# Differential attention: two softmaxes weighed on VectorE, or weighed and added on TensorE by diagonal matrices while they are turned

**Trace summary.** The page is one execution under the profiler, slowest core; times in us unless marked ns, Lnnn a source line. Parts: engine busy times, 40 slices in busy tenths (PEclk is TensorE's granted clock), DMA queues, the critical chain, the costliest instruction groups (busy, mean ns, idle before and its releaser), DMA issues. The chain is left out here.

```text
span 3403.8 us, 34541 instructions
## 1 busy us (share of the span) xinstructions
PE 2827.2 (83%) x13244; PEld 2260.4 (66%) x13244; DVE 1657.7 (49%) x2448; ACT 1023.7 (30%) x1512; POOL 409.5 (12%) x285
## 2 busy tenths in 40 slices
PE   7995666889899999699866568999989635789997
PEld 4675666667778887478756555777768425568775
DVE  4653444454456633543533434676442533367654
ACT  4642111333433223342411122222232331332222
POOL 4542121100000000000011113000120000210002
PEclk9997888989999999899878778999999755899998
DMA  5221000233123232222000001222323000112231
GB/s 170 99 93 63 1 1 1 93 102 100 38 89 104 93 92 82 68 81 87 26 6 1 1 0 50 81 93 85 107 93 96 25 1 1 44 56 90 90 106 56
DMA packets 81339, 217.99 MB, mean 64 GB/s; under 512 B 13149, under 2 KB 29805, under 8 KB 80115
## 3 DMA queue, kind: packets, MB, share of 16 engines
q1 hardware_dynamic: 76704, 202.42, 18.7%
q10 hardware_dynamic: 4472, 13.35, 1.1%
HBM read 211.51 MB, written 9.48 MB: 65 GB/s over the span
## 5 line engine op out<-in xcount | busy, mean ns | idle before, releaser
L230 DVE TENSOR_TENSOR w_low<-w_raw,w_high 128x1024 fp32r<-128x1024 f32 (+2 forms) x338 | 409.6, 1213 | 888.9 <-ACT w_high L220 888.8
L291 PE MATMUL bank<-x_high,w_high 128*128 128x512 f32 x1840 | 746.4, 406 | 63.5 <-DVE x_low L481 37.4
L292 PE MATMUL bank<-x_low,w_high 128*128 128x512 f32 x1840 | 732.9, 398 | 0.0
L293 PE MATMUL bank<-x_high,w_low 128*128 128x512 f32 x1840 | 731.8, 398 | 0.0
L220 ACT ACTIVATE w_high<-w_raw 128x1024 fp32r<-128x1024 f32 (+2 forms) x380 | 386.3, 1019 | 631.8 <-PE bank L293 510.3
L291 PEld LDWEIGHTS bank<-x_high,w_high 128*128 128x128 f32 x1840 | 349.1, 190 | 179.5 <-issue 62.7
L292 PEld LDWEIGHTS bank<-x_low,w_high 128*128 128x128 f32 x1840 | 349.2, 190 | 87.6 <-issue 5.8
L293 PEld LDWEIGHTS bank<-x_high,w_low 128*128 128x128 f32 x1840 | 348.7, 189 | 84.3
L291 PE MATMUL bank<-f_high,w_high 128*128 128x512 f32 x528 | 208.9, 396 | 0.9 <-DVE w_low L230 0.9
L293 PE MATMUL bank<-f_high,w_low 128*128 128x512 f32 x528 | 209.3, 396 | 0.0
L292 PE MATMUL bank<-f_low,w_high 128*128 128x512 f32 x528 | 208.9, 396 | 0.0
(11 more groups left out here) (529 smaller groups left out, 4371.2 us busy)
## 6 DMA issues: line engine op xcount, KB each, us to landing
w_raw<-in_ffn_in_dram SPq DMA_DIRECT2D x132, 512.0 KB, 3.5
w_raw<-in_ffn_out_dram SPq DMA_DIRECT2D x48, 512.0 KB, 3.5
w_raw<-in_gdn_in_dram SPq DMA_DIRECT2D x24, 512.0 KB, 3.5
w_raw<-in_mix_in_dram SPq DMA_DIRECT2D x22, 512.0 KB, 3.6
w_raw<-in_ffn_out_dram SPq DMA_DIRECT2D x24, 384.0 KB, 3.1
w_raw<-in_swa_qk_dram SPq DMA_DIRECT2D x12, 512.0 KB, 3.5
bias_rows<-bias_row ACTq DMA_DIRECT2D x4, 1280.0 KB, 15.3
w_raw<-in_mix_gate_a_dram SPq DMA_DIRECT2D x8, 512.0 KB, 3.4
```

What stands on the lines that cost most here:

```text
L230: (on or self.nc.vector).tensor_tensor(self.low[c % SPLIT][:, 0:w], self.raw[c % RAW][:, 0:w], self.high[c % SPLIT][:, 0:w].bitcast(F32), ...
L291: nc.tensor.matmul(out, wh, high[:, k, :], start=k == 0, stop=False)
L292: nc.tensor.matmul(out, wh, low[:, k, :], start=False, stop=False)
L293: last = nc.tensor.matmul(out, wl, high[:, k, :], start=False, stop=k == depth - 1)
```

**Starting point.**

| what | value |
|---|---|
| median of 3 runs | 3406.5 us (3406.25 to 3407.82) |
| time of the profiled execution | 3405.57 us |
| span of the profiled execution, first to last instruction | 3403.8 us |
| mean granted TensorE clock over the span | 0.902 of full speed |
| TensorE busy | 2827.2 us (83%) |
| VectorE busy | 1657.7 us (49%) |
| differential attention stage | about 2661.9 to 2731.2 us, 69.3 us (2% of the span) |

**Computes.**

```python
def diff_attention(q, k, v, lam, rel_bias):
    ...
        s = jnp.einsum('bhcqd,bhckd->bhcqk', q_blk, kt).astype(jnp.float32) * dh ** -0.5
        s = jnp.where(dist >= 0, s + bias[None, :, None], -jnp.inf)
        p = jax.nn.softmax(s, axis=-1)
        attn = p[:, :, 0] - lam * p[:, :, 1]
        return jnp.einsum('bhqk,bhkv->bhqv', attn.astype(v.dtype), vt)
```

**Patch.** The weighing passes of `weigh` go away for items with two softmaxes. VectorE instead writes two 128 by 128 diagonal matrices from the identity: `F[par][:, 0]` holds the reciprocals of the first sums on its diagonal, `F[par][:, 1]` the reciprocals of the second sums times minus `lam`. `turn` no longer transposes the weighed block: for each block of 128 keys it multiplies the unweighed exponentials of set 0 by the first diagonal and those of set 1 by the second, and adds both in PSUM. The product with a diagonal matrix turns and weighs at once. Minus `lam` is computed once, in the first `weigh`. Items with one softmax are left as they were, though the two small tensors are allocated in their stages too.

```diff
@@ attention @@
         tot = mem("tot", P, 2, 2)
+        F = [mem(f"factors{i}", P, 2, P) for i in range(2)]
+        minus_lam = mem("minus_lam", P, 1)
         N = len(items)
@@ turn @@
                 for j in range(len(it["values"])):
-                    last = nc.tensor.transpose(PS[4 + j // 4][:, (j % 4) * P:(j % 4 + 1) * P],
-                                               L[par][:, j * P:(j + 1) * P], C["ident"][:])
+                    out = PS[4 + j // 4][:, (j % 4) * P:(j % 4 + 1) * P]
+                    if len(it["softmaxes"]) == 1:
+                        last = nc.tensor.transpose(out, L[par][:, j * P:(j + 1) * P], C["ident"][:])
+                    else:
+                        second = it["softmaxes"][1][0]
+                        nc.tensor.matmul(out, L[par][:, j * P:(j + 1) * P], F[par][:, 0, :], start=True, stop=False)
+                        last = nc.tensor.matmul(out, L[par][:, second + j * P:second + (j + 1) * P], F[par][:, 1, :],
+                                                start=False, stop=True)
                 last.then_inc(turned, 1)
@@ weigh @@
                 if more:
-                    c, d = more[0]
-                    steps(nc.vector.tensor_scalar(L[par][:, c:d], L[par][:, c:d], tot[:, par, 1:2], C["lam"][:, 0:1],
-                                                  ALU.mult, ALU.mult))
-                    steps.wait()
-                    nc.vector.scalar_tensor_tensor(L[par][:, a:b], L[par][:, a:b], tot[:, par, 0:1], L[par][:, c:d],
-                                                   ALU.mult, ALU.subtract).then_inc(probs_ready, 1)
+                    if t == 0:
+                        steps.one(nc.vector.tensor_scalar(minus_lam[:], C["lam"][:], -1.0, None, ALU.mult))
+                    steps.one(nc.vector.tensor_scalar(F[par][:, 0, :], C["ident"][:], tot[:, par, 0:1], None, ALU.mult))
+                    nc.vector.tensor_scalar(F[par][:, 1, :], C["ident"][:], tot[:, par, 1:2], minus_lam[:, 0:1],
+                                            ALU.mult, ALU.mult).then_inc(probs_ready, 1)
```

**Forecast.** The prediction took VectorE's weighing and TensorE's turn, end to end, as the bound. Added turn instructions less 5.6 us saved gave +10.0 to +16.5 us by clock, middle +13: 3405.57 + 13 = 3418.6, plus 0.93 for the median, 3419.5 us; range 3411 to 3425.

**Effect.** New time over old: 1.0044, so close to no change.

| | before | after |
|---|---|---|
| median, 6 runs each | 3406.5 us (3404.5 to 3407.8) | 3421.4 us (3416.8 to 3426.6) |
| ratio, 95% interval | | 1.0044 (1.0031 to 1.0057) |
| profiled execution | 3405.57 us | 3426.6 us |
| span | 3403.8 us | 3424.8 us |
| stage, first score to end of the last output | 69.2 us | 82.4 us |

The change is slower by 0.44%. A second set of runs gave 1.0041 (1.0028 to 1.0053). The medians lie 14.9 and 12.4 us above those of the kernel before.

What follows compares the result with a forecast made beforehand.

Steps and rivals of the forecast that it cites:

- The closed ring: Differential attention's stage: VectorE's weighing and TensorE's turn run end to end, with VectorE's logits waiting 14 times, 12.5 us.
- Where it shows: VectorE's logits: their wait for the turn should rise from 12.5 to about 31 us, the stage ending 13 us later.
- VectorE's saving, 5.6 us: VectorE's weighing: 15.9 us of passes go; 5.5, 4.6 and 0.2 us of new instructions come.
- Two passes for one: TensorE's turn: 80 float32 products show as 160 instructions where 40 transposes stood, 120 more.
- The price between 112 and 213 ns: TensorE's turn: an added instruction costs 112 ns at 2.4 GHz, 213 at 1.2; the 120 cost 13.4 to 25.6 us.
- the rival of the high clock: Clock stays at 2.4 GHz through the stage: +7.8 us, about +3 with cheaper old work; mostly or wholly high, chance 0.15.
- The clock's rhythm: TensorE in the stage: the rise to 2.4 GHz should come about one item earlier, during the 4-block turn; +13 us.
- the case of +16.5 us: Clock rises at the end of the 4-block turn, so only the 1-block turn gains, 1.6 us.
- The rival of the idle gap: Gap ahead of the 4-block turn (0.86 us) stays or grows, rise no earlier: +16.5 to +18.1 us; rhythm kept or worse, 0.17.
- the middle of two cases: Clock rising at the start of the 4-block turn, +10.0 us, or at its end, +16.5 us; +13 us was taken.
- Transposes and the clock: By the page's rule, replacing the turn's transposes would lift the clock more than assumed, towards the time of 3409.5 us.
- The chances: Whole kernel: slower by over 0.2% 0.82, within 0.2% 0.16, faster 0.02; left over 0.02, taken as slower.

Runs made afterwards that it cites:

- the two kernels with fewer idle products: Changed kernel and kernel before, each with 1 to 3 unread TensorE products ahead of most or all turns: 1.0016, stage 72.6 us; 0.9993, stage 64.5 us.
- idle products beside it: Kernel before, with GpSimd scaling set 1 and unread TensorE products (0, 0, 2, 1) ahead of turns of 1 to 4 blocks: 3396.8 us, 0.9973.
- with GpSimd: Kernel before, with reciprocals taken earlier and GpSimd scaling set 1 in place of VectorE's first weighing pass: 3405.8 us, 0.9992, stage 62.8 us.
- products only: Kernel before, weighing kept, each block's transpose replaced by two float32 products with the identity: 3426.3 us, 1.0052, stage 86.7 us.
- matrices only: Changed kernel with its diagonal matrices written but unread and the turn kept as 40 transposes: 3401.2 us, 0.9976, stage 63.0 us.

**Why the prediction was right, and where it was not.**

The time forecast was 3419.5 us, the median 3421.4; the forecast of the stage, +13 us, was measured as 13.3 and 13.4.

- *The closed ring.* Shown from both sides: the shorter weighing alone takes 6.1 us out of the stage, the longer turn alone puts 17.5 us in, and VectorE waits 14 times in each.
- *Where it shows.* VectorE's wait for the turn had been forecast at 31 us and was 28.2: no logits wait behind the last two turns, and 2.7 us of the stage's growth lie in the tail.
- *VectorE's saving, 5.6 us.* Busy time fell by 5.7 us; the two new forms took 286 and 346 ns where 288 and 346 were written, minus lam 153 ns.
- *Two passes for one.* 160 instructions, 80 on each line, and the 4-block turn at 1.2 GHz is 16 passes in VectorE's wait of 3.94 us.
- *The price between 112 and 213 ns.* The stage with 2.4 GHz nearly throughout was 72.6 us, +3.4 us; the rival of the high clock had been worked out at +3. Its two parts were right as well: 13.4 - 5.6 = 7.8 us for the change at 2.4 GHz, measured as 72.6 - 64.5 = 8.1 us between the two kernels with fewer idle products, and 3.2 + 1.5 = 4.7 us for cheaper old work, measured as 69.2 - 64.5 = 4.7 us. So the bound of that case was right, and the clock made the other 10 us.
- *The clock's rhythm: the step that failed, inside a right sum.* The prediction had the rise come during the 4-block turn in every head. In the first profile of the changed kernel, in the second and third head, it came at that turn's end, as in the case of +16.5 us. What brought the sum down to 13.3 us lay at the two ends, which the prediction had not worked out. In the first head the clock had risen before the 2-block turn, which the prediction had at 1.2 GHz, and again before the 4-block turn: VectorE's four waits grew by 0.74, 0.10, 1.51 and 0.93 us (1 to 4 blocks), 3.3 us together, where that case has 30 x 213 ns less 0.4 us, 6.0 us. In the last head the clock rose during the 4-block turn, and the last products with the values, 3.19 us before, took 1.2 us less:

```profile
2749.76 2.01 PE L652 MATMUL bank<-probs_turned,diff_v 128*128 128x128 f32 x14
```

  From the end of the last 3-block item's weighing to the end of the stage it took 6.35 us before and 8.92 after, 2.6 us more, where that case has 21 x 213 ns less 0.7 us of weighing, 3.8 us. The turns between were 0.7 us dearer than in that case. 16.5 - 2.7 - 1.2 + 0.7 = 13.3 us. The forecast of +13 was thus right in size and partly right by chance: it took the middle of two cases, and the heads lay at either side of it.
- *The rival of the idle gap.* It was right for the second and third head, though not for the reason given: TensorE's gap ahead of the 4-block turn closed to 0.20 us (0.86 before), and the clock still did not rise before the turn was over.
- *Transposes and the clock.* The Trainium skill's page TensorE: Matmul & The Clock Gate (Part 4: PE-mode transpose) has it that transposes do not count for the clock as products do. The runs don't bear it out: with 160 transposes in place of 160 product passes the clock in the stage was 0.87 and not below 0.77, and with the same matrices written but only 40 transposes it was 0.70. On the rule that a transpose should be issued as one (the Trainium skill's page Perfetto Trace Analysis, Optimizing Tensor Performance, Transposes) the runs agree: one pass in place of two.
- *The chances.* Their sum for slower, 0.82, leaves out the 0.02 that the prediction says it takes as slower.

**What to carry to other kernels.**

Where two engines hand one buffer back and forth, the work of both counts in full, and moving work from one to the other only pays if it is cheaper there; a third engine that is idle beside them can take it off the path (here GpSimd, 6.4 us of the stage; the time showed a gain, 9.7 us, only with idle products beside it). Before weighing on TensorE, count passes: a plain float32 product was two here, and two products in place of a transpose are four times the instructions. If TensorE waits in every round, look at the granted clock ahead of what others wait for: idle products in the gaps, no longer than the gaps, brought its 4-block turns from 3.94 to 2.21 us.

**What had not been expected.**

- Executions of one kernel begin the same stage up to 8 us apart (2661.45 and 2669.64 us for the changed kernel), from stages ahead of it. A difference of two spans under some 8 us says nothing of the edit; the stage's own length was the same to 0.2 us in the two profiles.
- Four transposes for each block held the clock better than two products with as many instructions (0.87 against 0.77); at a held clock the two stages differ by 1.1 us. Why the rhythm differs stays open.
- What an edit gains in its stage can be lost behind it: with GpSimd 6.4 us were gained in the stage, and 2.5 us more passed behind it, 1.6 of them right behind the stage at a lower clock. A much longer stage (products only) met the same; one as short (matrices only) didn't.
